# Gate products of the remote chunks as plain fp32 in four column groups, ahead of the split

## What was changed

The gate products of the own chunks (n = 0) stay. Those of the remote chunks take the modulated features in fp32, before they are split, and the fp32 weights, padded to 32 columns for each k tile in a new buffer `wif_wide`. The eight k tiles go to the four groups of 32 columns of the array in turn, so that 128 rows come out, which the transposing products with `pair_if` add up. `if_rows` grows to 128 partitions. The remote groups move to the step after their modulation, two or three steps earlier than before, and the chain `CH` moves two steps earlier. A low part now waits until the gates of its group are made, as it overwrites their source.

```diff
+        wif_wide = sb(top, "wif_wide", [P, KT, 2 * N_IF])
...
-        with nc.sbuf_tensor("if_rows", [2 * N_IF, 4 * P], F32) as if_rows:
+        with nc.sbuf_tensor("if_rows", [P, 4 * P], F32) as if_rows:
...
-            GATES_AT[at + 4 + (len(chunks) - 1) // 2].append(n)
-            GATES_END = at + 4 + (len(chunks) - 1) // 2 + 1
+            gates_at = at + 2 if n else at + 4
+            GATES_AT[gates_at].append(n)
+            GATES_END = gates_at + 1
...
+                    pe.wait_ge(rows_copied, n)
+                    pe.wait_ge(h32_done, 2 * (n + 1))
                     for K in range(KT):
-                        at = 2 * N_IF * K
-                        for r in (1, 0):
-                            src = hown[r][:, K, CTXO:HO] if n == 0 else hrem[r][:, first - 3:first - 3 + chunks, K, :]
-                            last = nc.tensor.matmul(side[1][:, 0:w], few[:, at:at + P], src,
-                                                    start=(K == 0 and r == 1), stop=(K == KT - 1 and r == 0))
+                        q = 32 * (K % 4)
+                        last = nc.tensor.matmul(side[1][q:q + 32, 0:w], wif_wide[:, K, :], hrem_raw[1][:, first - 3:first - 3 + chunks, K, :],
+                                                start=(K < 4), stop=(K >= 4), tile_position=(0, q))
                     last.then_inc(rows_full, 1)
...
+                        parts = P if n else 2 * N_IF
-                        last = nc.tensor.matmul(side[3][:, c * N_IF:(c + 1) * N_IF], if_rows[:, k * P:(k + 1) * P], pair_if[0:2 * N_IF, :],
+                        last = nc.tensor.matmul(side[3][:, c * N_IF:(c + 1) * N_IF], if_rows[0:parts, k * P:(k + 1) * P], pair_if[0:parts, :],
                                                 start=True, stop=True)
...
                 def low(c):
                     dve.wait_ge(hhi_done, c + 2)
+                    if c >= 0:
+                        dve.wait_ge(rows_full, c // 4 + 2)
...
+                then(nc.vector.memset(wif_wide[:, :, :], 0.0))
                 dve.wait_ge(wif_hi, 1)
+                nc.vector.tensor_copy(wif_wide[:, :, 0:N_IF], wif)
...
-                        nc.vector.tensor_copy(if_rows[:, 0:w], side[1][0:2 * N_IF, 0:w]).then_inc(rows_copied, 1)
+                        parts = P if n else 2 * N_IF
+                        nc.vector.tensor_copy(if_rows[0:parts, 0:w], side[1][0:parts, 0:w]).then_inc(rows_copied, 1)
```

More of the change, by code:

```diff
@@ L959, in gates @@
                     w = chunks * P
-                    pe.wait_ge(h_ready, units)
                     if n == 0:
+                        pe.wait_ge(h_ready, units)
                         pe.wait_ge(wif_split, 1)
                         pe.wait_ge(mod_made, PAIRS)
-                    else:
-                        pe.wait_ge(rows_copied, n)
-                    for K in range(KT):
-                        at = 2 * N_IF * K
-                        for r in (1, 0):
-                            src = hown[r][:, K, CTXO:HO] if n == 0 else hrem[r][:, first - 3:first - 3 + chunks, K, :]
-                            last = nc.tensor.matmul(side[1][:, 0:w], few[:, at:at + P], src,
-                                                    start=(K == 0 and r == 1), stop=(K == KT - 1 and r == 0))
+                        for K in range(KT):
+                            at = 2 * N_IF * K
+                            for r in (1, 0):
+                                last = nc.tensor.matmul(side[1][:, 0:w], few[:, at:at + P], hown[r][:, K, CTXO:HO],
+                                                        start=(K == 0 and r == 1), stop=(K == KT - 1 and r == 0))
+                        last.then_inc(rows_full, 1)
+                        return
+                    pe.wait_ge(rows_copied, n)
+                    pe.wait_ge(h32_done, 2 * (n + 1))
+                    for K in range(KT):
+                        q = 32 * (K % 4)
+                        last = nc.tensor.matmul(side[1][q:q + 32, 0:w], wif_wide[:, K, :], hrem_raw[1][:, first - 3:first - 3 + chunks, K, :],
+                                                start=(K < 4), stop=(K >= 4), tile_position=(0, q))
                     last.then_inc(rows_full, 1)
```

## The program it belongs to

```python
h = rmsnorm(x, norm_g) * (1 + scale[:, None]) + shift[:, None]
q, k, v, o, z_a, g_if, u, v_b, z_b, g_a, g_b = split_cols(h @ w_in)
if_pre = (g_if.reshape(B, T, 2, 2, H_A) + b_if).astype(jnp.float32)
h_a, Cn, nn_, mn = mlstm_bidir(heads(q) * (DH_A ** -0.5), heads(k), heads(v), if_pre, C0, n0, m0, n_chunks)
...
# mlstm_bidir: li is the log input gate, lf the log forget gate
lf = jax.nn.log_sigmoid(jnp.transpose(if_pre[:, :, :, 1, :], (0, 2, 3, 1)))
b = jnp.cumsum(lf, axis=-1)
w = bL[..., None] - b + li
C_loc = jnp.einsum('bhcs,bhcsv,bhcsk->bhcvk', e, v, k)
```

## Where the time went without the edit

| what | value |
|---|---|
| median of 3 runs | 843.11 us (842.21 to 843.41) |
| profiled execution, own time | 843.68 us |
| span of its slowest core | 842.1 us (cores 838.4 to 842.1) |
| TensorE busy | 811.6 us, 96% |
| VectorE busy | 407.6 us, 48% |
| ScalarE busy | 276.2 us, 33% |
| GpSimd busy | 76.2 us, 9% |
| chain that ended last | 89% TensorE |

### Profiler output for the unedited kernel

How to read it: one execution, slowest core, us unless ns; L and a number is a source line. 1 busy time by engine, 2 the same in 40 slices (tenths; PEclk the granted TensorE clock), 3 DMA queues, 4 the chain that set the end, 5 groups by cost and what they waited for, 6 DMA issues and landing times.

```text
span 842.1 us, 13180 instructions; the slowest of 8 cores (838.4 to 842.1 us)
## 1 busy us (share of the span) xinstructions
PE 811.6 (96%) x5054; PEld 732.8 (87%) x5054; DVE 407.6 (48%) x686; ACT 276.2 (33%) x403; POOL 76.2 (9%) x77
## 2 busy tenths in 40 slices
PE   3799999999999999999999999999999999999995
PEld 1499999999998888888888888888999999988994
DVE  2566979967342215312422232322533557577763
ACT  1256777675331103111310130111334332235240
POOL 1024533300000000000000000000100000000011
PEclk9789999999999999999999999999999999999997
DMA  8999867646660003100310030002395542356641
GB/s 252 330 272 281 245 220 221 190 141 191 168 187 1 1 0 101 51 1 1 101 51 0 1 100 26 1 0 73 114 310 171 182 128 82 123 172 225 201 131 53
DMA packets 30445, 107.32 MB, mean 127 GB/s; under 512 B 3612, under 2 KB 3868, under 8 KB 29616
## 3 DMA queue, kind: packets, MB, share of 16 engines
q1 hardware_dynamic: 26784, 90.44, 34.8%
q0 software_dynamic: 3312, 14.78, 5.2%
q10 hardware_dynamic: 288, 1.26, 0.7%
HBM read 97.15 MB, written 9.32 MB: 126 GB/s over the span
## 4 chain that ended last, share of the span: by engine, by line
PE 89%; DMA 4%; DVE 3%; SPq 2%; issue 1%; ACT 1%; POOLq 0%; DVEq 0%; ACTq 0%; POOL 0%
PE blk L882 37%; PE blk L921 29%; PE blk L898 8%; PE side L997 5%; DMA mod_b<-w_mod 2%; PE side L970 2%; SPq L479 1%; PE side L1037 1%; PE blk L854 1%; PE side L1035 1%; DMA hrem_raw<-x_rem 1%; PE side L1016 1%; DMA wlo_raw<-w_units 1%; PE side L1057 1%; ACT whi L659 1%
## 5 line engine op out<-in xcount | busy, mean ns | idle before, releaser
L882 PE MATMUL blk<-whi,hrem 128*128 128x512 f32 x896 | 283.1, 392 | 0.0
L882 PEld LDWEIGHTS blk<-whi,hrem 128*128 128x128 f32 x896 | 168.3, 188 | 36.2
L1219 DVE TENSOR_TENSOR wlo<-wlo_raw,whi 128x1024 fp32r<-128x1024 f32 x119 | 151.6, 1295 | 86.3 <-ACT whi L659 84.4
L882 PE MATMUL blk<-wlo,hrem 128*128 128x512 f32 x448 | 174.9, 390 | 0.0
L921 PE MATMUL blk<-hown,whi 128*128 128x272 f32 (+1 forms) x848 | 170.0, 296 | 0.0
L659 ACT ACTIVATE whi<-wlo_raw 128x1024 fp32r<-128x1024 f32 x119 | 122.1, 1051 | 79.4 <-DMA wlo_raw<-w_units 79.4
L921 PEld LDWEIGHTS blk<-hown,whi 128*128 128x128 f32 x848 | 136.5, 188 | 0.2
L1315 DVE SCALAR_TENSOR_TENSOR kslot<-blk,ew,kslot 128x256 fp32r<-128x256 f32 x56 | 27.0, 483 | 216.0 <-ACT vslot L710 216.0
L921 PE MATMUL blk<-hown,wlo 128*128 128x272 f32 (+1 forms) x424 | 127.6, 301 | 0.6 <-DVE stage L1310 0.6
L708 ACT ACTIVATE kslot<-blk,ew 128x256 fp32r<-128x256 f32 x56 | 26.6, 475 | 257.2 <-PE blk L882 242.0
L882 PEld LDWEIGHTS blk<-wlo,hrem 128*128 128x128 f32 x448 | 84.2, 188 | 17.1
(11 more groups left out here) (267 smaller groups left out, 1006.3 us busy)
## 6 DMA issues: line engine op xcount, KB each, us to landing
wlo_raw<-w_units SPq DMA_DIRECT2D x119, 512.0 KB, 4.4
hrem_raw<-x_rem SPq DMA_DIRECT2D x14, 512.0 KB, 7.5
mod_a<-w_mod SPq DMA_DIRECT2D x12, 512.0 KB, 15.2
own_d<-stage SPq DMA_DIRECT2D x20, 272.0 KB, 4.8
wlo_end_raw<-w_units SPq DMA_DIRECT2D x9, 512.0 KB, 4.4
run_state<-state POOLq DMA_DIRECT2D x4, 514.0 KB, 5.2
state_d<-run_state POOLq DMA_DIRECT2D x4, 514.0 KB, 4.1
Sh<-state_d POOLq DMA_DIRECT2D x4, 514.0 KB, 4.6
```

Of the source, the lines that this page charges most:

```text
L882: last = nc.tensor.matmul(b[:, c, :], hrem[l][:, 2 * s.g + c, K, :], w_part(r, n)[:, k * 512:(k + 1) * 512], start=(K == 0 and q == 0), st ...
L1219: nc.vector.tensor_tensor(w_part(1, n), w_raw(n), w_part(0, n).bitcast(F32), ALU.subtract).then_inc(w_split, 1)
```

## Expected

TensorE was taken to bound the kernel where the change acts; remote gate products falling from 13.2 to 6.95 us (6.2 us saved) plus a covered 0.6 us wait gave 836.4 us, range 834.3 to 840.0 us.

## Timing with the edit

Change in run time: -0.91%.

| what | before | after |
|---|---|---|
| median | 842.66 us (841.87 to 843.41, 4 runs) | 834.07 us (833.41 to 835.79, 4 runs) |
| ratio | 1 | 0.9909, 95% interval 0.9896 to 0.9922 |
| span of the slowest core, profiled | 842.1 us | 832.8 us |
| TensorE busy | 811.6 us | 804.5 us |
| VectorE busy | 407.6 us | 408.2 us |

The ratio on the 843.11 us of before gives 835.4 us (834.4 to 836.5), 7.7 us less. That is 1.0 us under the predicted 836.4 us and inside the range; the plain median of the four runs, 834.07 us, is 8.6 us under that of the kernel before and lies 0.2 us under the range's lower end. Some executions are slow ones, in which the cores of one die show a lower granted clock, and the times and ratios of the experiments leave them out (one of the four with one column group, at 872.1 us, and three of the nineteen of the kernel before that were measured beside the experiments).

What follows compares the result with a forecast made beforehand.

Steps and rivals of the forecast that it cites:

- TensorE bounds the stretch, so its time comes off the end: From 34 us on the waits run almost unbroken through TensorE, so time taken from it there shortens the kernel.
- The price of the new form, taken from the modulation products: Remote gate products: 1.87 us for 16 fp32 records, 0.94 us for the two-chunk group, scaled from modulation's 2.81 us for 24.
- The change of shape, put at 0.1 us a group: Some 0.1 us added to each remote group's products for changing array shape, making 6.95 us in all.
- The wait of 0.6 us for VectorE's gated stage, to be covered by the first group's products at their earlier place: The first remote group's 1.9 us of products land before TensorE's wait for VectorE and cover it: 0.6 us more saved.
- The strongest way to slower: Column groups do not overlap at 512 columns: remote gate products 24.1 us against 13.2 us, kernel 854 us; slower overall 0.05.
- The milder one: Low parts held behind the gates upset VectorE, said to be near full there; no size given; slower overall 0.05.
- The sum: Remote gate products from 13.2 us to 6.95 us, saving 6.2 us, plus 0.6 us of wait covered: 836.4 us.

## Afterwards

### Why the prediction was right

**The cause.** The kernel became 7.7 us faster (ratio 0.9909, 0.9896 to 0.9922) because four fp32 products of 32 columns run side by side in the four column groups of TensorE's array, so that the remote gate products take 6.55 us in place of 13.19 us, in a stretch where TensorE sets the time. With all eight products of a group in one column group, and the transposes contracting 32 rows in place of 128, a group of four chunks took 6.99 us, and the kernel 854.3 us (ratio 1.0146); with two column groups 3.56 us and no gain (ratio 0.9994); with four 1.85 us. Padding to 32 columns or leaving out the split brings nothing without the overlap.

**TensorE bounds the stretch, so its time comes off the end.** Right. From the end of the own gate products to the first keys-and-values block the chain of waits took 138.77 us before and 131.45 us after, 7.32 us less, and the part behind it stayed (598.9 and 598.65 us).

**The price of the new form, taken from the modulation products.** Right. It was read from 24 records of 256 columns at half the clock (2.81 us), doubled for the columns, halved for the clock and taken for 16 records. That gave 1.87 us for a group and 0.94 us for the small one; measured were 1.85 and 1.00 us, as a fixed part of some 0.14 us a group (see the end) does not halve with the columns. Four records run in 0.43 us at full clock and 512 columns, as four of 256 columns did at half the clock. An untiled fp32 product of 256 columns took 0.43 us in two records, so a record of 512 columns would take 0.43 us, and the eight products in one column group took 6.99 us for 16 records, 0.44 us each: a record costs the same whether it uses 32 or 128 columns of the array, and only the number side by side makes it cheap. The Trainium skill, "TensorE: Matmul & The Clock Gate", section "Measured speedup vs the span model", gives 2.38 times for three column tiles of 32 with 512 columns. No run here has three; these runs show 1.96 times for two (6.99 / 3.56) and 3.78 times for four (6.99 / 1.85), nearer to the number of tiles than the 2.38.

**The change of shape, put at 0.1 us a group.** The term, 0.4 us in all and taken from no row, was wrong in make-up. A group's 1.85 us already includes its own start and end. On top the block behind each new group takes 6.25 us in place of 6.05 us, 0.8 us in all, which the sum left out. Against it, the small transposing products cost less than before, although the prediction had them unchanged: with 128 rows contracted in place of 32 they took 0.80 us for four chunks and 0.35 us for two, against 0.99 and 0.54 us, 0.76 us in all. That these two misses nearly cancel is luck. The Trainium skill, "TensorEngine Tiling (Array Packing)", section "Key Properties", says that a change of tiling mode drains the engine. The traces fit that, although they show the time and not the drain: the difference is a fixed 0.19 us, the same for four chunks as for two, and with 32 or 64 rows it comes back. The transposes of 128 rows use the whole array like the blocks around them; those of 32 or 64 rows don't.

**The wait of 0.6 us for VectorE's gated stage, to be covered by the first group's products at their earlier place.** Right. It vanished in the changed kernel. With the old products at the new place (3.69 us a group) it vanished too, and the kernel was 0.1% faster (0.9989, 0.9978 to 0.9999); with the new products at the old place it stayed at 0.6 us (ratio 0.9920). Counted from the end of the own gate products, VectorE finishes that stage after 27.1 us in the kernel before and in the changed one, and TensorE comes to the block that needs it after 26.7 us before and 29.6 us after: the group's products and its transposes, 1.85 and 0.80 us, now lie ahead of it. With the old products at the new place VectorE finishes later too, after 29.2 us, but TensorE comes only after 31.6 us.

**The strongest way to slower did not happen, but its price was nearly right.** Had the column groups not overlapped, the products were to take 24.1 us and the kernel 854 us; with all of them in one column group they took 24.5 us and the kernel 854.3 us.

**The milder one did not happen either.** It was that the low parts, held behind the gates, upset VectorE, which was called near full there. VectorE's low parts now wait for the gates, yet TensorE waited for VectorE nowhere in the stretch. Nor was VectorE near full: before the change it was busy 101.9 of the 140 us from 100 to 240 us, 73%, with single slices at nine tenths.

**The sum.** Products 6.64 us, transposes 0.76 us, the wait 0.6 us, and a net 0.1 us less in the other blocks, less 0.8 us behind the new products: 7.3 us, which is the shortening of the stretch. The prediction had 6.8 us (843.1 less 6.8 is 836.3; its forecast says 836.4). The 0.5 us between them is the size of the shape changes: its sum had 6.95 us for the products and their change of shape where 6.55 us held both, and left out the 0.76 us of the transposes, the 0.1 us and, the other way, the 0.8 us. That the whole kernel gained 7.7 us and not 7.3 us is within the interval of the ratio (6.6 to 8.8 us).

### What to carry to other kernels

When a product has at most 32 output columns and TensorE is the bottleneck, spread its k tiles over the four column groups and let a later product that is needed anyway add up the four partial rows: here that took a group of eight fp32 products from 6.99 us to 1.85 us, below the two-pass fp32r form at 3.72 us, and it needs no split operands. Count all four groups before changing over, as two only broke even here. Take the price from any product of that form in the same trace, scaled by its columns and by the granted clock of its window, and charge the changes of array shape on both sides; here removing one gave 0.19 us and adding one cost 0.2 us.

### What the runs showed of the hardware that was not expected

- Contracting more rows can be faster: the same transposing products (two records each, 16 columns) took 0.80 us for four chunks with 128 rows and 0.99 us with 32 or 64 rows. A block behind them took 6.14 us in place of 6.25 us.
- The block behind the new products takes 0.2 us more than behind the old ones (6.25 against 6.05 us), whether one, two or four column groups were used (6.24, 6.24, 6.25 us).
- The overlap is almost exact: 6.99, 3.56 and 1.85 us for one, two and four groups are 16, 8 and 4 turns of 0.428 us (a twelfth of 6.99 less 1.85 us; 6.85, 3.42, 1.71 us) and 0.14 us at the ends.
